# One engine or two for the PSUM copies of eight transposed attention heads

### What does this kernel compute?

```python
def stick_breaking_mixer(q, k, v):          # 8 heads of 64, 1024 keys
    ...
    def block(args):                        # 128 queries each
        z = jnp.einsum('bhqd,bhkd->bhqk', q_blk, kh) * scale
        log_rest = jnp.where(causal, jax.nn.log_sigmoid(-z), 0.0)
        between = lax.cumsum(log_rest, axis=3, reverse=True) - log_rest
        log_a = jax.nn.log_sigmoid(z) + between
        a = jnp.where(causal, jnp.exp(log_a), 0.0)
        return jnp.einsum('bhqk,bhkd->bhqd', a, vh)
```

### What does the change do?

Bank 7 is no longer copied by VectorE; ScalarE copies banks 6 and 7 in one instruction of 1,024 columns. The two semaphores of the copies become one. The place of ScalarE's copy in its own order of work stays what it was, and so do all other instructions. `wide(6)` is the view of banks 6 and 7 as 1,024 columns.

```diff
             def turn_a(h):
                 pe.wait_ge(sem["a_done"], h + 1)
                 if h:
-                    pe.wait_ge(sem["aT_evac_act"], h)
-                    pe.wait_ge(sem["aT_evac_dve"], h)
+                    pe.wait_ge(sem["aT_evac"], h)
...
             def values(h):
-                pe.wait_ge(sem["aT_evac_act"], h + 1)
-                pe.wait_ge(sem["aT_evac_dve"], h + 1)
+                pe.wait_ge(sem["aT_evac"], h + 1)
...
-            def turned(h):                                   # VectorE
-                dve.wait_ge(sem["aT_pe"], h + 1)
-                if h >= 2:
-                    dve.wait_ge(sem["av_pe"], h - 1)
-                dve.tensor_copy(aT[h % 2][:, 4:8, :].rearrange("p c q -> p (c q)"), ps[:, 7, :]).then_inc(sem["aT_evac_dve"], 1)
...
             split_lo(24)
-            turned(3)
             break_stick(4)
...
             break_stick(7)
-            turned(6)
             memory_keys_out(4)
...
             def turned(h):                                   # ScalarE
                 act.wait_ge(sem["aT_pe"], h + 1)
                 if h >= 2:
                     act.wait_ge(sem["av_pe"], h - 1)
-                f(aT[h % 2][:, 0:4, :].rearrange("p c q -> p (c q)"), ps[:, 6, :]).then_inc(sem["aT_evac_act"], 1)
+                f(aT[h % 2][:].rearrange("p c q -> p (c q)"), wide(6)).then_inc(sem["aT_evac"], 1)
```

More of the change, by code:

```diff
@@ L111 @@
 m_hi m_lo m_sq m_sum_pe rm_ready rmem_ready
-kb_hi kb_ready k_scaled z_pe rest_made z_read a_done aT_pe aT_evac_act aT_evac_dve av_pe yb_made ybT_pe ybT_hi ybT_lo km_left
+kb_hi kb_ready k_scaled z_pe rest_made z_read a_done aT_pe aT_evac av_pe yb_made ybT_pe ybT_hi ybT_lo km_left
 merged mT_pe mT_hi mT_lo x1_made x1T_pe x1T_hi x1T_lo ssq_made sum_made r_norm
@@ L669, in _ @@
             pe.wait_ge(sem["z_read"], SB_HEADS)
-            aT_read = (("aT_evac_act", SB_HEADS), ("aT_evac_dve", SB_HEADS))
+            aT_read = (("aT_evac", SB_HEADS),)
             linear(U_WA + 1, yaT_hi, yaT_lo, 0, 1, middle=turn_half(0, "yb_made", "ybT_pe", ybtok, aT_read), at=3)
@@ L1097, in _ @@
             keys_lo(1)
-            turned(0)
             break_stick(2)
             split_lo(23)
-            turned(1)
             break_stick(3)
             keys_scaled(2)
-            turned(2)
             keys_lo(2)
             split_lo(24)
-            turned(3)
             break_stick(4)
             break_stick(5)
-            turned(4)
-            turned(5)
             keys_scaled(3)
@@ L1121, in _ @@
             break_stick(7)
-            turned(6)
             memory_keys_out(4)
             split_lo(27)
-            turned(7)
             memory_keys_out(5)
```

### What does the profiler show before the change?

One profiled execution on the slowest core, in us unless ns is written; L12 is line 12 of the kernel. 1 busy time (PEld: TensorE's weight loads), 2 busy tenths in 40 slices (PEclk: granted clock), 3 DMA queues, 4 the chain that ended last, 5 costly groups with the idle time before them and its releaser, 6 DMA issues.

```text
span 533.4 us, 6029 instructions; the slowest of 8 cores (521.8 to 533.4 us)
## 1 busy us (share of the span) xinstructions
PE 497.0 (93%) x2368; PEld 416.9 (78%) x2368; DVE 342.9 (64%) x344; ACT 283.3 (53%) x318; POOL 0.2 (0%) x4
## 2 busy tenths in 40 slices
PE   0999899999999999999969969999999989999995
PEld 0787688888888888877968969877788768888884
DVE  1793974235876536567944593699763688778783
ACT  3845454344674213755431541686665796666753
POOL 0000000000000000000000000000000000000000
PEclk9999989999889999999997977888998978888999
DMA  7960420625953004020201397589974799999201
GB/s 203 336 221 0 159 79 1 237 80 165 308 194 122 0 1 154 6 79 0 80 15 65 106 316 288 176 257 315 329 249 174 230 323 347 339 348 346 117 1 40
DMA packets 13564, 90.72 MB, mean 170 GB/s; under 512 B 1632, under 2 KB 1888, under 8 KB 3040
## 3 DMA queue, kind: packets, MB, share of 16 engines
q1 hardware_dynamic: 12816, 88.63, 49.6%
q10 hardware_dynamic: 720, 1.70, 1.1%
HBM read 89.81 MB, written 0.52 MB: 169 GB/s over the span
## 4 chain that ended last, share of the span: by engine, by line
PE 76%; DVE 11%; ACT 6%; issue 5%; DMA 2%; SPq 0%; ACTq 0%; DVEq 0%
PE ps L341 45%; PE ps L328 13%; PE ps L786 6%; DVE W_lo L836 3%; PE ps L563 3%; DMA x_raw<-x_t 2%; ACT W_hi L1289 1%; DVE el L1075 1%; PE ps L455 1%; PE ps L484 1%; DVE Kb L839 1%; PE ps L552 1%; PE ps L354 1%; ACT Kb L1289 1%; PE ps L662 1%
## 5 line engine op out<-in xcount | busy, mean ns | idle before, releaser
L836 DVE TENSOR_TENSOR W_lo<-raw,W_hi 128x2048 fp32r<-128x2048 f32 x78 | 176.9, 2287 | 62.1 <-ACT W_hi L1289 60.9
L1289 ACT ACTIVATE W_hi<-raw 128x2048 fp32r<-128x2048 f32 (+1 forms) x77 | 144.7, 1892 | 81.0 <-PE ps L341 52.7
L341 PE MATMUL ps<-W_hi,X_hi 128*128 128x512 f32 x184 | 75.6, 411 | 2.4 <-DVE fx L881 2.4
L341 PE MATMUL ps<-W_hi,X_lo 128*128 128x512 f32 x184 | 74.1, 403 | 0.0
L341 PE MATMUL ps<-W_lo,X_hi 128*128 128x512 f32 x184 | 74.0, 402 | 0.0
L328 PE MATMUL ps<-X_hi,W_hi 128*128 128x512 f32 x128 | 42.7, 415 | 14.0 <-DVE X_lo L861 14.0
L341 PEld LDWEIGHTS ps<-W_hi,X_hi 128*128 128x128 f32 x184 | 36.0, 196 | 9.7 <-DVE fx L881 2.8
L341 PEld LDWEIGHTS ps<-W_hi,X_lo 128*128 128x128 f32 x184 | 36.1, 196 | 7.8
L341 PEld LDWEIGHTS ps<-W_lo,X_hi 128*128 128x128 f32 x184 | 36.0, 196 | 7.0
L328 PE MATMUL ps<-X_lo,W_hi 128*128 128x512 f32 x128 | 41.3, 405 | 0.0
L328 PE MATMUL ps<-X_hi,W_lo 128*128 128x512 f32 x128 | 40.8, 401 | 0.0
(11 more groups left out here) (228 smaller groups left out, 818.2 us busy)
## 6 DMA issues: line engine op xcount, KB each, us to landing
raw<-weights SPq DMA_DIRECT2D x79, 1024.0 KB, 9.8
x_raw<-x_t SPq DMA_DIRECT2D x3, 1024.0 KB, 13.8
raw<-weights SPq DMA_DIRECT2D x2, 512.0 KB, 9.0
x_raw<-x_t SPq DMA_DIRECT2D x2, 512.0 KB, 10.0
mask<-constants ACTq DMA_DIRECT2D x1, 512.0 KB, 4.1
X<-x_own ACTq DMA_DIRECT2D x1, 512.0 KB, 10.6
gfin<-g_final_rows ACTq DMA_DIRECT2D x1, 512.0 KB, 14.3
out_own<-X SPq DMA_DIRECT2D x2, 256.0 KB, 2.3
```

The source lines that it names most:

```text
L341: mm = pe.matmul(bank, a(kx + k), w, start=(first and k == 0 and n == 0), stop=(last and k == 3 and n == 2), skip_group_check=True)
L836: dve.tensor_tensor(W_lo[s][:], raw[RAW_SLOT[u]][:], W_hi[s][:].bitcast(F32), ALU.subtract).then_inc(sem["lo_dve"], 1)
L1289: return act.activation(dst, src, func, **kw)
```

### What were the times without the change?

| what | value |
|---|---|
| time, median of 3 | 534.22 us (533.63 to 534.48) |
| profiled execution, own time / span in the trace | 535.14 us / 533.4 us |
| PE busy, DVE busy, ACT busy | 93%, 64%, 53% of the span |
| chain that ended last | PE 76%, DVE 11%, ACT 6%, issue 5% |
| DVE copies of `aT` (L1083, 128x512) | 8 of 688 ns |
| ACT copies of `aT` (L1289, 128x512) | 8 of 597 ns |
| ACT sigmoid out of PSUM, 128x1024 (`zs`) | 7 of 1021 ns in 240 to 335 us |
| `W_lo` subtraction on DVE (L836, 128x2048) | 78 of 2287 ns |
| scan on DVE (L1075, 128x1024) | 8 of 2290 ns |
| matmul L563 waiting for the DVE copy L1083 | 8.1 us in 2 waits |

### Faster or slower?

Run time went down by 1.3%.

The kernel takes 527.19 us (median of 4, 526.21 to 528.71) against 534.03 us before (median of 4, one more than were given ahead, 533.63 to 534.48). The ratio is 0.9874, 95% interval 0.9848 to 0.9900: 6.84 us less.

A forecast was written before the change was run, and what follows sets the result against it. The prediction took TensorE as the bound, with two holes ahead of heads 3 and 6; gains of 1.7 and 2.4 us summed to 4.1 us saved, nothing certain counted for the clock: 530.1 us, range 526.5 to 533.4.

The forecast's parts named there:

- The bound is TensorE, with two holes that VectorE's late copy ends.: At heads 3 and 6, TensorE's values' matmuls stand still 4.15 and 3.94 us until VectorE's copy of bank 7.
- VectorE is late by its order, not by the length of its copy.: VectorE's copies for heads 3 and 6 stand in program order behind a weight split and a scan; they are not long.
- A wide ScalarE copy takes 1.03 us, 0.43 more than a half.: ScalarE's 1,024-wide PSUM read was priced from the sigmoids at 1.02 us against 0.60, about 0.43 us more per head.
- Head 2's values slipped: Head 2's values already start when ScalarE's copy ends, so they slip by 0.43 us, and head 3 with them.
- Head 3 gains 1.7 us, head 6 2.4 us.: Values' matmuls start near 276.7 instead of 278.39 us at head 3, near 316.1 instead of 318.48 at head 6.
- At the other heads the wide copy did hide: At heads other than 3 and 6, TensorE has other work in front, so the wider copy was expected to hide.
- Nothing certain for the clock, at most 3 us.: TensorE's clock behind the holes may add to the gain: nothing certain counted, at most 3 us more.
- The stream of weights behind the attention may give part of it back.: In later stages, chained to TensorE's progress, weights stream close to the DMA limit, which may return part; no size given.

### Why was the prediction right, and which term was too small?

The main cause: in the kernel before, VectorE's half of two copies, those of heads 3 and 6, stood in VectorE's own program order behind a split of the weights and behind a 1,024-wide scan. TensorE stood still for 4.15 and about 3.7 us waiting for them and then ran several microseconds at a clock near the lower of its two levels (0.56 of full speed over the 7.8 us behind head 3, on the slowest core). With ScalarE copying both halves the holes are 1.82 and about 1.2 us. The attention stage fell from 99.1 to 92.8 us (means of the eight cores; 100.3 to 93.3 between the slowest cores), and the kernel from 534.03 to 527.19 us.

- *The bound is TensorE, with two holes that VectorE's late copy ends.* Right, and shown from both sides. On another chip, by the spans of the cores with a mean clock of at least 0.97, the kernel took 507.5 us instead of 516.9 when ScalarE alone copied only heads 3 and 6, and 517.35 when it alone copied the six others.
- *VectorE is late by its order, not by the length of its copy.* Right. With its eight copies kept and two moved ahead in its order, the kernel took 524.02 us, beside 525.19 for the changed kernel and 531.86 for the one before, all on one chip. What stood ahead of the copies is seen in VectorE's timeline before the change:

```profile
275.23 2.29 DVE L836 TENSOR_TENSOR W_lo<-raw,W_hi 128x2048 fp32r<-128x2048 f32 x1 [6.95 <-ACT W_hi L1289]
277.55 0.69 DVE L1083 COPY aT<-ps 128x512 f32<-128x512 f32 x1
...
314.18 2.29 DVE L1075 TENSOR_TENSOR_SCAN el<-el,ones 128x1024 f32<-128x1024 f32 x1 [0.64 <-ACT el L1289]
316.51 1.22 DVE L1077 TENSOR_TENSOR zs<-zs,el 128x1023 f32<-128x1023 f32 x1
317.65 0.68 DVE L1083 COPY aT<-ps 128x512 f32<-128x512 f32 x1
```

At head 3 VectorE was not even busy: it stood idle for 6.95 us until ScalarE had made the high part of the weights that the split needs, with the copy behind the split in its order. At head 6 it was busy with the scan and the multiplication of head 7.

- *A wide ScalarE copy takes 1.03 us, 0.43 more than a half.* Right: it took 1.026 us. Head 2's values slipped, their wait growing from 0.26 to 0.81 us, by 0.55 us instead of the 0.43 forecast. The Trainium skill, "VectorE: DVE Perf Modes", section "The TRN2 errata", prices a ScalarE read of PSUM at 172 cycles of a 1.2 GHz clock and one more for each column; an estimate from that is 997 ns for 1,024 columns and 570 for 512, near the 1,026 and 597 measured here.
- *Head 3 gains 1.7 us, head 6 2.4 us.* Right. Counted from the first scores, head 3's values start 1.77 us earlier (mean of the cores), and from head 4's values to head 6's it is 2.52 us less. At the other heads the wide copy did hide: from head 0's values to head 1's it is 5.7 us and from head 4's to head 5's 5.4, before and after.
- *Nothing certain for the clock, at most 3 us.* This is the step that was mis-sized, and it is why 4.1 us were forecast and 6.84 measured. 2.0 us came from it (mean of the cores): from the start of head 3's values to head 4's 13.75 us instead of 15.0, and from head 6's to head 7's 7.98 instead of 8.73. I had argued from one earlier wait of 2.40 us, behind which the clock was 0.67, that a hole of about 2 us costs the clock as much as one of 4. It does not on average: with holes of 1.82 us one core of the profiled execution kept its full clock (12.2 us to head 4) and the others lost about 1.6 us or more. Where ScalarE alone copied only heads 3 and 6, so that head 2's wait stayed at 0.26 us, all eight cores kept it behind the same hole of 1.82 us. How much the clock was worth in all, the kernel with its holes filled by unused matmuls shows: with both waits as long as before, its stage took 92.8 instead of 99.1 us and its core spans fell by 6.3 us. So before the change some 6 us lay in the clock behind the holes, beside the 4.15 and 3.7 us of the holes themselves. The change won back 2.0 of them; about 4 are still lost behind the shorter holes.
- The Trainium skill, "TensorE: Matmul & The Clock Gate", Part 1, says that the throttled state is the default and that activity releases it. By that rule the filled kernel must keep its clock with nothing else changed, and the trace agrees: 1.00 in the 8 us behind head 3, where it was 0.56 in the 7.8 us before the change.
- *The stream of weights behind the attention may give part of it back.* It did not for the slowest core: 198.0 us before and 197.7 after from the end of the stage to the end. On the mean of the eight cores these stages did take longer, 196.9 us against 194.5: before the change cores 0 to 3 ran them in 191.8 to 194.4 us, at a clock of 0.96 from 335 to 420 us, but they were not the ones that set the time. The prediction looked for this at the DMA; what went with the length of the later stages was TensorE's clock. Whether the change has a part in the lower clock of the mean core is not shown; on another chip, where both kernels were run side by side, the slower and the faster cores both gained (8.7 and 7.2 us).

Between the slowest cores of the two profiled executions the stage gives 7.0 us; the first scores came 0.8 us later and what follows took 0.3 less, which makes 6.5 us. Why the first scores came later, and the 0.3 us from there to the 6.84 of the medians, was not traced.

### What carries over to other kernels?

When an engine waits long for a short instruction of another, look at what stands ahead of that instruction in its own program, and move it there first: two lines moved brought 7.8 us here, and the copy taken to another engine 6.7. Then look at the next engine in the same way: in the changed kernel ScalarE's copy of head 3 in turn stands behind a split of weights, 4.8 us after the transposes that it needs are done. Moving it ahead was not tried. Price a hole in TensorE's work by its length and by the slow matmuls behind it, counted from the durations of the same matmuls elsewhere (2.6 to 3.65 us behind the holes against 1.9 elsewhere for the values of one head). And before two kernels are compared by the time of the slowest core, compare the granted clock of that core's later stages.

### What was not expected of the hardware?

A hole of 1.82 us, or of 1.17 us with a short one of 0.7 ahead of it, cost the clock on some cores and not on others in one execution: with only heads 3 and 6 copied by ScalarE alone, the values of head 6 took 2.0 us on four cores and 3.6 to 3.7 on four. With a hole of 1.82 us ahead of head 3, all eight cores of that kernel kept the clock and seven of eight of the changed kernel did not; they differ in the wait just ahead of it, 0.26 and 0.81 us at head 2. Whether that wait decides it was not tested, and what does is open.

With two of VectorE's copies moved, two cores of a die ran at a granted clock of 0.81, between the two levels, from 335 to 420 us while the other two had 1.00. On core 0 it was 0.81 from 296 us, still within the attention, to about 450 us, but for the hole at head 6. What follows the attention took 196.6 us on core 0 and 186.0 on core 2, of spans of 520.2 and 508.6 us. The Trainium skill, "TensorE: Matmul & The Clock Gate", Part 1, tells of a peak-current limiter that takes a die to 13/16 of the clock (0.81) once three of its cores run dense matmuls. The value agrees; that it takes the whole die does not, as in that execution two cores of each die went down and the other two did not, and the measurement decides.
